# Slabs by depth in the first projection, windowed attention by column, and a later schedule of weight pieces in a two-block transformer kernel

### What is the reference?

```python
# first block
u = rms_norm(x, mix_norm_g) @ w_in                        # 1024 -> 4096: q, k, v of both attentions, z
a = rms_norm(diff_attention(dq, dk, dv, lam, slopes), g)  # 4 heads, over all 2048 keys
b = dilated_attention(bq, bk, bv, slopes)                 # 8 heads, three dilations
x = x + (concatenate([a, b]) * silu(z)) @ w_out
gate = sigmoid(rms_norm(x, ple_norm_g) @ w_ple_gate)
x = x + gate * (p @ w_ple_proj)
# second block
xn = rms_norm(x, norm_g)
q, k, v, z = split(xn @ w_in)                             # 16 query heads, 4 key heads of 64, z of 1024
o = banded_attention(q, k, v, t5_table, 128, sinks)       # softmax with a sink per head, 128 keys back
x = x + (o * silu(z)) @ w_out
return rms_norm(x, final_g)
```

### What does the change do?

In the first projection the first unit covers four tiles, and their tokens come in five slabs by depth (1, 1, 2, 2 and 2 blocks of 128 rows of x); the first weight chunk comes in two halves, and the gain is applied inside the splits of the slabs. In the third stage the pieces of the weights are split in other units, none in units 1 to 5, and VectorE makes the low parts of all pieces from the third on. In the last stage the values are written by column (128 columns of queries, two heads on 64 partitions each), the reciprocals of the softmax totals are spread over partitions by matmuls with the identity in four batches, z is computed by column and gated by a tanh, every second copy out of PSUM goes to ScalarE, the rows are no longer turned, and the output projection runs in halves of its depth, with square, scale and store in halves of the row.

```diff
@@ -218,11 +218,12 @@
     PAIRS = [(2 * n, 2 * n + 1) for n in range(NT // 2)]
+    FIRST_TILES = (0, 1, 2, 3)
     LAST_WIDE = max(g for g, (kind, _) in enumerate(IN_GROUPS) if kind in "kv")
     UNITS = []
     for g, (kind, _) in enumerate(IN_GROUPS):
         if kind in "kv":
-            UNITS += [(g, tiles) for tiles in (reversed(PAIRS) if g == LAST_WIDE else PAIRS)]
+            UNITS += [(g, tiles) for tiles in (reversed(PAIRS) if g == LAST_WIDE else [FIRST_TILES] + PAIRS[2:] if g == 0 else PAIRS)]
         else:
             UNITS.append((g, tuple(range(OT))))
     FIRST_UNIT = [min(u for u, unit in enumerate(UNITS) if unit[0] == g) for g in range(len(IN_GROUPS))]
@@ -230,7 +231,9 @@
     FIRST_OF_LAST_WIDE = FIRST_UNIT[LAST_WIDE]
     STEPS, CHUNKS, RAWS, ACCS, STAGES, TURNED, XS = 4, 5, 2, 5, 2, 3, 3
     TOTAL_CHUNKS = STEPS * len(IN_GROUPS)
-    EARLY_TILES = 4
+    SLABS = [(0, 1), (1, 2), (2, 4), (4, 6), (6, 8)]
+    EARLY_TILES = 6
+    SINGLE = len(SLABS) - len(FIRST_TILES)
...
@@ -372,10 +407,18 @@
         @block.sync
         def _(sp):
-            def load_x(t):
-                if t >= XS:
-                    sp.wait_ge(halved, t - XS + 1)
-                sp.dma_start(x_of(t), a["x_columns"][t]).then_inc(x_loaded[t % XS], 16)
+            def load_x(i):
+                if i > XS:
+                    sp.wait_ge(halved, i - XS + 1)
+                if i < len(SLABS):
+                    first, last = slabs_columns(i)
+                    sp.dma_start(x_flat(i), a["x_slabs"][:, first:last]).then_inc(x_loaded[x_slot(i)] if i else x_first, 16)
+                else:
+                    src = a["x_columns"][i - SINGLE].rearrange("p k n -> p (k n)")
+                    sp.dma_start(x_flat(i), src).then_inc(x_loaded[x_slot(i)], 16)
+
+            def load_w_half(half):
+                sp.dma_start(w_raw[:, 0, half], a["w_in"][0][:, half]).then_inc(w_loaded[0] if half else w_first, 16)
...
@@ -427,19 +472,21 @@
                     ready.load_v(sp, 1)
             sp.dma_start(gain[:, :], a["mix_gain"]).then_inc(gain_loaded, 16)
-            load_x(0)
-            load_w(0)
-            load_x(1)
+            for half in range(2):
+                load_x(half)
+                load_w_half(half)
+            load_x(2)
             load_w(1)
-            load_x(2)
+            load_x(3)
             load_w(2)
+            load_x(4)
             load_w(3)
-            load_x(3)
-            load_x(4)
+            load_x(item_of(4))
+            load_x(item_of(5))
...
+            def square_x(i):
+                if i >= len(SLABS):
+                    act.wait_ge(gained, i - len(SLABS) + 1)
+                elif i:
+                    act.wait_ge(h_lo_made, i + 1)
+                act.activation(x_flat(i) if i else rows[:, 0], x_flat(i), ACT.Square).then_inc(squared, 1)
+
+            def make_h_hi(i):
+                if i < len(SLABS):
+                    wait_x(act, i)
+                    if i == 0:
+                        act.wait_ge(gain_loaded, 16)
+                    for kt, x in slab_columns(i):
+                        ins = act.activation(h_hi[:, 0:len(FIRST_TILES), kt], x, ACT.Copy, scale=gain[:, kt:kt + 1])
+                    ins.then_inc(h_hi_made, 1)
+                else:
+                    act.wait_ge(gained, i - len(SLABS) + 1)
+                    act.activation(h_hi[:, i - SINGLE].rearrange("p k n -> p (k n)"), gained_flat(i), ACT.Copy)                       .then_inc(h_hi_made, 1)
+
+            def make_w_hi_half(half):
+                act.wait_ge(w_loaded[0] if half else w_first, 16)
+                act.activation(w_hi[:, 0, half], w_raw[:, 0, half], ACT.Copy).then_inc(w_hi_made if half else w_hi_first, 1)
...
+            for half in range(2):
+                make_h_hi(half)
+                make_w_hi_half(half)
+            for n in range(1, STEPS):
+                make_h_hi(n + 1)
+                make_w_hi(n)
+                square_x(n)
+                if n == 1:
+                    square_x(0)
+            square_x(STEPS)
+            for t in (4, 5):
+                make_h_hi(item_of(t))
             for u in range(len(UNITS)):
                 for i in range(len(tiles_of(u))):
...
+            def make_h_lo(i):
+                dve.wait_ge(h_hi_made, i + 1)
+                if i < len(SLABS):
+                    for kt, x in slab_columns(i):
+                        ins = dve.scalar_tensor_tensor(
+                            out=h_lo[:, 0:len(FIRST_TILES), kt], in0=x, scalar=gain[:, kt:kt + 1],
+                            in1=h_hi[:, 0:len(FIRST_TILES), kt].bitcast(F32), op0=ALU.mult, op1=ALU.subtract)
+                else:
+                    ins = dve.tensor_tensor(h_lo[:, i - SINGLE].rearrange("p k n -> p (k n)"), gained_flat(i),
+                                            h_hi[:, i - SINGLE].rearrange("p k n -> p (k n)").bitcast(F32), ALU.subtract)
+                ins.then_inc(h_lo_made, 1)
+
+            def make_w_lo_half(half):
+                dve.wait_ge(w_hi_made if half else w_hi_first, 1)
+                dve.tensor_tensor(w_lo[:, 0, half], w_raw[:, 0, half], w_hi[:, 0, half].bitcast(F32), ALU.subtract)\
+                   .then_inc(w_lo_first, 1)
...
+            for half in range(2):
+                make_h_lo(half)
+                make_w_lo_half(half)
+            for n in range(1, STEPS):
+                make_h_lo(n + 1)
+                make_w_lo(dve, n).then_inc(w_lo_made, 1)
+                if n == STEPS - 1:
+                    put_gain_in(item_of(4))
+                sum_slab(n)
+            sum_slab(STEPS)
+            for t in FIRST_TILES:
+                keep_mean(t)
+            make_h_lo(item_of(4))
+            put_gain_in(item_of(5))
+            make_h_lo(item_of(5))
...
+            def first_tiles(step):
+
+                for half in range(2):
+                    kt = 2 * step + half
+                    if step == 0:
+                        pe.wait_ge(w_lo_first, half + 1)
+                        pe.wait_ge(h_lo_made, half + 1)
+                    elif half == 0:
+                        pe.wait_ge(w_lo_made, step)
+                        pe.wait_ge(h_lo_made, step + 2)
+                    if kt == KT - 1:
+                        total_squares(FIRST_TILES)
+                    for t in FIRST_TILES:
+                        mm = three_passes(pe, acc[:, t], (h_hi[:, t, kt], h_lo[:, t, kt]), (w_hi[:, step, half], w_lo[:, step, half]),
+                                          kt == 0, kt == KT - 1)
+                        if kt == KT - 1:
+                            mm.then_inc(acc_full, 1)
+
             for u, (g, tiles) in enumerate(UNITS):
                 for step in range(STEPS):
                     n = STEPS * g + step
+                    if u == 0:
+                        first_tiles(step)
+                        continue
                     wait_w_lo(pe, n)
                     for i, t in enumerate(tiles):
...
@@ -1268,7 +1381,7 @@
         return slice(KT // 2 * (n % 2), KT // 2 * (n % 2 + 1))
     def by_dve(self, n):
-        return n >= 2 and (n % 2 == 1 or n < 2 * FIRST_LATE)
+        return n >= 2
...
-    EARLY = {0: [2], 2: [3], 4: [4], 5: [5], 6: [6], 7: [7, 8], 8: [9]}
+    PIECES = {0: [2], 2: [3], **{u: [u - 2] for u in range(6, unit_no["k2", 0])}}
+    PIECES[unit_no["k2", 0]] = [unit_no["k2", 0] - 2, unit_no["k2", 0] - 1]
+    PIECES[unit_no["k2", 1]] = [unit_no["k2", 1] - 1, unit_no["k2", 1]]
+    PIECES.update({u: [u] for u in range(unit_no["q2", 0], 2 * FIRST_LATE)})
     def pieces_after(u):
-        return EARLY.get(u, [u + 1] if u > max(EARLY) and u + 1 < 2 * FIRST_LATE else [])
+        return PIECES.get(u, [])
...
-                if (kind, f) == ("emb", KT - 2):
+                if (kind, f) == ("out", 2):
                     clear_other_rows()
...
-    TURN_STEP, FIRST_PROJECT = PAIRS + 1, PAIRS + 3
+    BATCH = PAIRS // 2
+    BATCHES = STEPS // BATCH
+    Z_QUARTERS = [(f, quarter) for f in range(KT) for quarter in range(4)]
     LATE = range(2 * FIRST_LATE, 2 * len(REST_GROUPS))
     OUT2_FIRST = REST_NO["out2", 0]
-    quarters_at = {-2: 4, -1: 4, **{s: 2 for s in range(PAIRS)}, PAIRS: 8}
-    late_at = {-1 + n: [piece] for n, piece in enumerate(LATE[:8])}
-    late_at.update({PAIRS + 1 + n: [piece] for n, piece in enumerate(LATE[8:])})
+    Z_STEPS = 12
+    quarters_at = {-2: 4, -1: 4, **{s: 2 for s in range(Z_STEPS)}}
+    late_at = {s: [piece] for s, piece in zip([-1, 0, 1, 2, 3, 4, 5, 6, 8, 9, 12, 13], LATE)}
+    SPREAD_AT = {5: 0, 9: 1, 13: 2, STEPS: 3}
+    NORM_AT, GATE_AT, LO_AT = {6: 0, 10: 1, 14: 2}, {7: 0, 13: 1, 14: 2}, {8: 0, 14: 1, 15: 2}
+    PROJECT_AT = {12: [(0, 0), (1, 0)], 13: [(2, 0)], 14: [(3, 0)], 15: [(0, 1), (1, 1)], STEPS: [(2, 1), (3, 1)]}
...
+            def spread_inv(b):
+                n = turn_no["spread", b]
+                act.wait_ge(turned, n + 1)
+                if b >= 2:
+                    act.wait_ge(y_lo_made, b - 1)
```

(157 more changed lines are left out.)

396 lines of the change are left out of this document (205 added, 191 removed).

### What does the profiler show before the change?

How to read it: one execution, slowest core, us unless ns; L and a number is a source line. 1 busy time by engine, 2 the same in 40 slices (tenths; PEclk the granted TensorE clock), 3 DMA queues, 4 the chain that set the end, 5 groups by cost and what they waited for, 6 DMA issues and landing times. The chain is left out here.

```text
span 902.1 us, 13888 instructions; the slowest of 8 cores (898.0 to 902.1 us)
## 1 busy us (share of the span) xinstructions
PE 857.7 (95%) x5302; PEld 728.8 (81%) x5302; DVE 468.2 (52%) x988; ACT 426.6 (47%) x747; POOL 186.6 (21%) x166
## 2 busy tenths in 40 slices
PE   2999999999999999999969999999989999999996
PEld 1888888888788888888847888877668999999986
DVE  4876333443534432000069998788737668546541
ACT  3455333234422334113255778767766565436631
POOL 0132320024200242003311323321300212008210
PEclk9999999999999999999999999999999999999999
DMA  6474142236622265595543516555036445415201
GB/s 168 136 211 163 50 138 86 79 95 188 184 79 86 94 182 187 172 258 156 141 151 113 156 50 201 183 165 166 20 103 186 135 141 163 130 50 192 77 23 46
DMA packets 69841, 119.55 MB, mean 133 GB/s; under 512 B 6240, under 2 KB 49424, under 8 KB 67344
## 3 DMA queue, kind: packets, MB, share of 16 engines
q1 hardware_dynamic: 69776, 118.67, 43.1%
HBM read 89.27 MB, written 29.38 MB: 132 GB/s over the span
## 5 line engine op out<-in xcount | busy, mean ns | idle before, releaser
L169 PE MATMUL p_acc<-p_w_hi,h_hi 128*128 128x512 f32 x608 | 242.4, 399 | 16.7 <-DVE p_w_lo L466 14.1
L171 PE MATMUL p_acc<-p_w_hi,h_lo 128*128 128x512 f32 x608 | 238.1, 392 | 0.0
L170 PE MATMUL p_acc<-p_w_lo,h_hi 128*128 128x512 f32 x608 | 237.5, 391 | 0.0
L169 PEld LDWEIGHTS p_acc<-p_w_hi,h_hi 128*128 128x128 f32 x608 | 114.9, 189 | 39.5 <-DVE p_w_lo L466 14.1
L171 PEld LDWEIGHTS p_acc<-p_w_hi,h_lo 128*128 128x128 f32 x608 | 114.7, 189 | 24.6
L170 PEld LDWEIGHTS p_acc<-p_w_lo,h_hi 128*128 128x128 f32 x608 | 115.1, 189 | 22.5
L466 POOL TENSOR_TENSOR p_w_lo<-p_w_raw,p_w_hi 128x1024 fp32r<-128x1024 f32 x28 | 66.8, 2393 | 273.3 <-ACT p_w_hi L505 273.3
L1020 ACT ACTIVATE d_w_t<-d_turn 128x384 f32<-128x384 f32 (+1 forms) x120 | 61.9, 541 | 54.0 <-PE d_turn L1183 54.0
L1114 DVE CUSTOM_DVE_ANT_0 e<-l_banks,dist 128x512 f32<-128x512 f32 x32 | 20.8, 687 | 109.1 <-PE l_banks L1170 108.8
L1170 PE MATMUL l_banks<-k,q 64*128 64x512 f32 (+2 forms) x504 | 71.2, 401 | 6.4 <-DVE d_neg_top L1114 5.2
L541 ACT ACTIVATE p_v_stage<-p_acc,p_inv 128x512 f32<-128x512 f32 x32 | 21.8, 688 | 100.1 <-PE p_acc L171 78.4
(11 more groups left out here) (212 smaller groups left out, 1581.7 us busy)
## 6 DMA issues: line engine op xcount, KB each, us to landing
w_raw<-in_w_rest SPq DMA_DIRECT2D x46, 512.0 KB, 4.7
p_w_raw<-in_w_in SPq DMA_DIRECT2D x32, 512.0 KB, 5.2
k<-k_parts SPq DMA_DIRECT2D x16, 1024.0 KB, 10.7
k_parts<-p_n_parts SPq DMA_DIRECT2D x44, 256.0 KB, 2.5
k_z<-in_x_columns SPq DMA_DIRECT2D x16, 512.0 KB, 5.2
v_rows<-p_v_stage SPq DMA_DIRECT2D x32, 256.0 KB, 4.0
v<-v_rows SPq DMA_DIRECT2D x8, 1024.0 KB, 8.0
k_parts<-last_parts SPq DMA_DIRECT2D x20, 256.0 KB, 2.5
```

Of the source, the lines that this page charges most:

```text
L169: pe.matmul(out, left[0], right[0], start=first, stop=False)
L170: pe.matmul(out, left[0], right[1], start=False, stop=False)
L171: return pe.matmul(out, left[1], right[0], start=False, stop=last)
```

### How long did it take before?

| what | value |
| --- | --- |
| median of 3 runs | 904.48 us (903.07 to 906.81) |
| the profiled execution's own time | 903.97 us |
| its span, slowest core | 902.1 us (others 898.0 to 901.9) |
| TensorE matmuls busy | 857.7 us, 95%, 5302 instructions |
| VectorE, ScalarE, GpSimd busy | 468.2, 426.6, 186.6 us |
| TensorE idle ahead of the first matmul | 14.1 us |
| granted clock, 860 to 870 us and 890 to 903 us | 0.85 and 0.80; 1.00 in most stretches |
| a high part of 128x1024 (ScalarE), a low part (VectorE, GpSimd) | 1.05, 1.23, 2.39 us |
| last matmul ends, end of the span | 895.3 us, 902.1 us |
| copy out of PSUM in the last stage (128x512, VectorE), bias and maximum (128x256) | 0.64, 0.48 us |

### Did it help?

The edit saved 1.2% of the run time.

The changed kernel takes 895.6 us (median of 4: 892.3, 895.0, 896.2 and 908.7) against 905.6 us: a ratio of 0.988, with a 95% interval of 0.984 to 0.992. In some executions of any of these kernels, such as that of 908.7 us, some cores run at a lower granted clock, and the ratios leave such executions out. The profiled execution took 895.0 us, with a span of 893.2 us on its slowest core; the median core went from 901.2 to 889.6 us.

The account below looks back on a forecast made before the run. TensorE was taken to bound the kernel, busy 857.7 of 902.1 us. Start 7, middle 2 and last stage 9 us sum to 18; with 1 us kept back the forecast was 887 us, 8 times in 10 between 881 and 895.

Parts of the forecast that it names:

- 1 us kept back: Whole kernel: 1 us of the 18 us sum held back for new waits on spread rows and gated halves.
- Start: First projection: slabs halve the first links' data, gain product dropped; first matmul near 9 us; up to 8 us, 7 taken.
- TensorE should not starve again: First projection: each weight chunk feeds 24 matmuls, not 12, so no more starving; part of the 7 us at the start.
- Middle: Third stage, first turn: its 2.2 us wait for a low part of y shrinks without weight pieces there; 2 us off.
- Last stage, the values: Last stage: a value matmul steps at about 0.055 us instead of 0.10; over 128 instructions that saves 6 us.
- Spread and row transposes: Last stage: spreading the reciprocals adds 64 instructions, 3.5 us; 16 row transposes go, 1.7 us.
- Waits and slow clock of the last stage: Last stage: two engines copying and a projection ordered by halves save 4 us of waits and slow clock.
- Behind the last matmul: Kernel's end: halving the square, scale and store saves under 1 us of the 6.8 us there.
- The way to the other side: Last stage: VectorE paces its 16 steps; 1.5 us more per step adds 24 us, ending at 910 us; no separate chance.

### Why was the prediction right in direction and too large in size?

The forecast was 887 us, 881 to 895 in its range, with a gain of 17 us after 1 us kept back; measured were 895.6 us and a gain of 10 us, a ratio of 0.988 (0.984 to 0.992). That is at the slow edge of the range: 895.6 lies just above it, and 0.988 of the 904.5 us that the forecast started from, 893.6, just inside. The main cause of the gain: in the first projection the first matmul starts 3.7 us earlier and TensorE is then fed without the 2.2 us gap (5.2 us in all), and the last stage is 5.2 us shorter, with another 0.8 us saved behind its last matmul. Most of those 5.2 us are waits (2.4) and stretches at half clock that stood next to the longest of them (1.9); the work of TensorE there fell by 0.7 us only. With the slabs alone the kernel took 0.9953 of its time, with the new last stage alone 0.9922, with the later weight pieces alone 1.000.

- **Start, forecast 7 us, measured 5.2.** Slabs by depth were to bring the first matmul from 14.1 to about 9 us and to feed TensorE from there on. The first half was right: the first matmul went from 13.3 to 9.6 us on the median core (14.1 to 9.0 on the slowest), and at the 25th matmul the kernel was 7.5 us ahead. The step that failed is "TensorE should not starve again". On all eight cores it waits 1 us near 37 us for the low part of the sixth tile; at the 193rd matmul the lead is 5.8 us, at the end of the projection 5.2. The other 1.3 us went in small steps that no single wait explains. On the slowest core of the profiled execution a weight chunk also landed late, shortly before 223.6 us, its low part was ready at 227.1, and TensorE stood for 2.5 us, once; that core ended its projection only 3 us ahead of the slowest one of before. With the first matmul made to wait for the whole first chunk and two slabs it ran 2.8 us later and the projection ended 2.2 us later, so most of an earlier first matmul is kept, not all.
- **Slow clock at the start.** At first a 512-column matmul stepped at 0.43 us, later at 0.23: the two levels of TensorE's clock, 1.2 and 2.4 GHz. That agrees with "TensorE: Matmul & The Clock Gate", section "Wait — 56ns, not 53.3ns?", of the Trainium skill for the lower level (426.7 ns); for the higher one it states 215.7 ns, and 0.23 us is what these runs show. Before, seven of the eight cores reached the higher level for good only between 21.0 and 24.5 us, all of them after the gap of about 2 us behind the sixth matmul, the slowest core after a first rise at 17.1 us and a fall at 20.5; the eighth did at 16.9 us. After, all eight rose once, between 11.2 and 15.4 us, and kept it through the first projection. That is 12 matmuls at the slow step before and 8 or 9 after (median of the cores).
- **Middle, forecast 2 us, measured a loss of 0.8.** This is the step that failed outright: the 2.2 us wait of the turn was put down to pieces that the change moves. The change moves those of units 4 and on; the wait stands behind the pieces of units 0 and 2, where ScalarE's split of 1.1 us and VectorE's of 1.23 us come just ahead of the high and low parts of y, and these stay. The second of them in the kernel before, the parts of y and the turn:

```profile
678.35 1.10 ACT L1285 ACTIVATE w_hi<-w_raw 128x1024 fp32r<-128x1024 f32 x1
...
679.48 1.23 DVE L1290 TENSOR_TENSOR w_lo<-w_raw,w_hi 128x1024 fp32r<-128x1024 f32 x1 [0.48 <-ACT w_hi L1285]
679.67 1.50 ACT L1522 ACTIVATE k_h_hi<-m_turn 128x384 fp32r<-128x384 f32 x2
680.63 1.50 DVE L1637 TENSOR_TENSOR k_h_lo<-m_turn,k_h_hi 128x384 fp32r<-128x384 f32 x2
...
682.19 1.02 PE L1752 MATMUL m_turn<-m_chosen,m_bucket_values 32*16 32x384 f32 x2 [2.23 <-DVE k_h_lo L1637]
```

  With those two also moved, in one execution, the wait fell from 2.2 to 0.4 us, a new one of 1.2 us came, and the stage still fell by 1.5 us, since the granted clock behind the wait no longer dropped on any core. The whole stage scatters by a few us among the cores, with this clock and with a wait for GpSimd that comes on some; the loss of 0.8 us is read where cores with the same waits and clock are compared (131.6 to 131.8 us before, 132.6 after) and in the step below. The later pieces have a price of their own, which the forecast did not have: in the last units of the stage they hold up the three copies of v, and the last stage starts later. ScalarE and VectorE at the end of the third stage after:

```profile
797.24 1.04 ACT L1398 ACTIVATE w_hi<-w_raw 128x1024 fp32r<-128x1024 f32 x1
798.32 1.23 DVE L1403 TENSOR_TENSOR w_lo<-w_raw,w_hi 128x1024 fp32r<-128x1024 f32 x1 [1.10 <-ACT w_hi L1398]
...
799.91 0.42 ACT L1697 ACTIVATE q_hi<-m_scaled 128x256 fp32r<-128x256 f32 x1 [1.63 <-DVE m_scaled L1801]
800.24 1.19 ACT L1703 ACTIVATE k_v<-l_banks,m_inv 128x256 f32<-128x256 f32 x3
```

  and before, where only the last of the three copies was still open when TensorE's last matmul of the stage had begun at 803.3 us:

```profile
800.71 0.82 ACT L1588 ACTIVATE k_v<-l_banks,k_inv 128x256 f32<-128x256 f32 x2
803.64 0.47 ACT L1588 ACTIVATE k_v<-l_banks,k_inv 128x256 f32<-128x256 f32 x1 [2.10 <-PE l_banks L171]
```

  The step from the last matmul of the stage to the first score grew from 1.1 to 1.9 us on all eight cores, and did so with the later pieces alone too. That the v copies are what holds it up is read from these lines; it was not tried by itself.
- **Last stage, the values: forecast 6 us, measured 4.8, of it 4.5 at like clock, and 1.0 given back next to them.** A value matmul in the new form, 64 weight columns in place of 128, was priced from inside a group, 0.055 us with 64 weight columns, and inside the group that is what it is: (0.66-0.28)/7. But entering such a group from matmuls with 128 weight columns takes 203 ns where it took 109, and leaving it 202 where it took 84. These switches come about once each way in each of the 16 steps and cost some 3 us over the stage; the average of a value instruction is 71 ns, not 55, and the transposes ahead of them, which hold the way in, rose from 114 to 130 ns. "TensorEngine Tiling (Array Packing)", section "Key Properties", of the Trainium skill says that changing the tiling mode drains the engine; the two extra 0.1 us per group agree with it. The average over the 448 such instructions of the second stage, 68 ns with the waits taken out, was there to be read before and holds the switches.
- **Spread and row transposes.** The 64 matmuls that spread the reciprocals were put at 3.5 us, the 16 row transposes that go at 1.7; measured 3.9 and 1.7.
- **Waits and slow clock of the last stage: forecast 4 us, measured about 4.3.** The waits went from 3.1 to 0.7 us (mean of the cores), 2.4 us. From 855 to 875 us the granted clock before was 0.91 on five cores, 0.83 on two and 1.00 on one; the half-clock stretches began between 0.3 us ahead of and 1.7 us behind the end of the 2.2 us wait and cost 1.9 us on average. After, none of the eight cores had one before its last matmul. That the wait brings the clock down is argued from their places and not shown here: five cores with the old last stage, in two other kernels, had the same wait and kept the full clock. Against the gain, z, the projection, the scores and x took 0.5 us more at like clock, which the forecast did not have. The rows of the slowest core after, at the place where before it read 9.42 and 7.83 us busy at clocks of 1.00 and 0.85:

```profile
850.00:860.00 10.00, 10.00 (x101) 1.00 0.01 2
860.00:870.00 10.00, 9.30 (x92) 1.00 0.01 2
```

  The size was right, the reason half wrong: the wait was to go because two engines copy out of PSUM and the projection is ordered by halves. With every copy out of PSUM back on VectorE the stage took the same 84.65 us, so sharing them between two engines was no part of it. What removed the wait and the slow clock is the rest of the new form and order; which piece of it was not tried.
- **Behind the last matmul.** Square, scale and store by halves were to save under 1 us; 0.8 measured.
- **The way to the other side** was a last stage paced by VectorE, which takes more of the work there, at 910 us (the forecast's own terms, 887 and 24, make 911). It did not come: with more work on VectorE than in the change itself the stage did not grow.

In sum the forecast had 1.8 us too much at the start, 2.8 in the middle, and about 3 in the last stage (at like clock 1.5 for the values, 1.0 for the transposes beside them, 0.4 for the spread and 0.5 for z, projection and scores, less 0.3 for waits and clock). Together 7.6 of the 18 us did not come, by the medians of the cores.

### What carries over to other kernels?

Price a group of matmuls from its first start to the first start of what follows, not from the pace inside it: each switch between 128 and 64 weight columns cost about 0.1 us here, so the longer a narrow group, the better it pays. Before work is moved off a wait, check in the timeline that it is this work that stands ahead of the wait; here the moved pieces came after it, and the two that mattered stayed. Work that is made later ends later: look at what it meets at the end of its stage. Price a long wait of TensorE with the clock behind it: here the 2.2 us waits were followed by stretches at half clock worth another 1.3 us and more on most cores, and in the third stage both went together. And a start that is 7.5 us ahead by the 25th matmul is only worth what the next tiles' preparation can keep up with.

### What did the runs show of the hardware?

The order of 64-column matmuls over the two halves of the output partitions made no difference: 71 ns on average in either order. In the last stage they start in pairs, 6 to 7 ns apart in alternating order and 13 to 14 ns head by head, with about 103 and 96 ns between the pairs.

The new last stage took 84.64 to 84.67 us on seven of the eight cores of the changed kernel and 85.2 on the eighth, where before the cores lay between 88.9 and 90.6 us. Before, the clock fell in the stage on seven cores; after, on none.

In the third stage a wait of 2.2 us stands at the same place in the kernel before and in six others. On 52 of their 56 cores the granted clock fell to half for 3.4 or 6.8 us, from at most 2 us behind the end of that wait. With the wait cut to 0.4 us and another of 1.2 us about 4 us later, in one execution, it fell on none of the eight.
